# A four-layer hybrid decoder step on eight cores: returned tile first in the odd mixers, modulation weights streamed in column groups

## The chip, the cores and the metric

The kernel runs on one Trainium2 chip, on all 8 of its cores. Each core handles one prompt sequence of 2048 tokens and 16 short sequences of 8 tokens; the cores share no data while they run. The metric is the device time in microseconds (us) of the slowest core. Engines are named as in the profile: PE (TensorE, matmuls), PEld (its weight loads), DVE (VectorE), ACT (ScalarE), POOL (GpSimd), SP (SyncE, DMA issue only).

## The reference

`DEPTH` is 4 and `D_MODEL` 1024. Every layer first makes six modulation vectors from the conditioning vector, then runs a mixer and an MLP:

```python
c_act = jax.nn.silu(c)
for l in range(DEPTH):
    mod = (c_act @ w_ada[l] + b_ada[l]).reshape(n, N_MOD, D_MODEL)
    sh1, sc1, g1, sh2, sc2, g2 = (mod[:, i] for i in range(N_MOD))
    h = modulate(rmsnorm(x, norm_g[l, 0]), sh1, sc1)
    # even l: two convolution mixers; odd l: the gated mixer below
    x = x + g1[:, None, :] * y
    h = modulate(rmsnorm(x, norm_g[l, 1]), sh2, sc2)
    x = x + g2[:, None, :] * (jnp.square(jax.nn.relu(h @ w_ff1[l])) @ w_ff2[l])
```

The odd mixer (layers 1 and 3), and what it returns of v:

```python
z = jax.nn.gelu(h @ w_in + b_in)
u, v = jnp.split(z, 2, axis=-1)
v = layernorm(v, ln_v_g, ln_v_b)
s = jnp.einsum('hts,bnshd->bnthd', ws, vc) + b_s   # per chunk of 128 rows, lower-triangular ws
y = (u * s) @ w_out
return y, v[:, -t:]
```

Only the last 128 normalised rows of v of each sequence are returned: one tile of the prompt, and the tile that holds the 16 short sequences.

## The kernel before

**Layout.** Activations lie with channels on the 128 partitions and tokens along the free axis. The 2176 tokens of a core are two groups: b = 0 has 1152 (segments 0 and 1 of 512 tokens, segment 2 the 128 short-sequence tokens), b = 1 has 1024 (segments 0 and 1). Each layer runs the mixer of b = 0, of b = 1, then the MLP of b = 0 and of b = 1.

**Products.** `product` (L400 of its line) makes one output tile of 128 channels: 8 or 16 matmuls of 128 weights columns by 512 (or 128) tokens into one PSUM bank. The `Ring` `ps` gives out the eight banks, oldest first, out of an allowed set: `MAIN` is banks 0 to 4. A bank is given again when its reader is done.

**Weights.** 228 slots of 128 x 4096 stream through three SBUF buffers (`ring`). POOL issues each load (L1458) once PE has finished the slot that was in the buffer. `w_ada` of layers 1 to 3 takes 12 slots a layer; they lie in the MLP of b = 0 of the layer before, one behind each of the eight `f1` slots and each of the four `f2` slots with a = 0. Layer 0 has four of them at the start and eight in the first even mixer.

**Modulation (`ada`, L420).** With 17 conditioning vectors in `cT`, a slot gives four channel tiles: 4 x 8 matmuls, each with 128 x 128 weights of `w_ada` as the stationary side and 17 columns of `cT` moving. DVE adds the bias behind each slot (L946), and twice a layer makes 1 + scale times the norm's gain (L952, L956).

**Odd mixer.** `odd` in the PE program has two phases. In the v phase each tile of 128 tokens takes two banks of 512 v columns: a bias matmul (L560) and eight matmuls (L562). ACT applies gelu into a row buffer `vraw` (L860). DVE takes statistics of both halves (`rows_stats`, L1287) and aggregates them (L1308); POOL makes the root of the variance; DVE normalises into `vnb` (`rows_normed`, L1295) one tile later. Then the u phase: for each output tile j and segment, eight matmuls for u and up to four gate matmuls (`L581`) into a second bank, both out of all eight banks. DVE makes gate times u in two passes (L1327, L1333). The output projection follows, in `MAIN` banks.

**The returned tile** is the last one (tile 8 of b = 0, tile 7 of b = 1). It has a `vraw` buffer of its own, and `rows_returned` makes its two passes of 128 x 1024 with gain and offset (L1277, L1281). They stand in the u phase, at g = 0, segment 1, behind gates j = 0 and j = 2. SP loads gain and offset at the mixer's start and stores the rows behind L1281.

**Norm steps.** The norm of the other group runs in small steps inside these programs: `tick()` advances a generator by one step, which on DVE is one pass over 128 x 512 (L978) and on ACT one L731. `row_ticks` says how many steps lie behind each v tile, `gate_ticks` where they lie among the gates (b = 0: only at g = 1, every second j). On DVE the first step of a norm does no work.

Lines of the helpers: L385 column sums for norms, L463 the convolution of the even mixers (32 matmuls of 128 x 32 weights at four column positions), L705 squares for norms, L781 and L783 evictions, L1014 residual sums, L1358 squares in the MLP.

Of the kernel before, what the change touches and what calls it, by code (L numbers as in the profile page):

```python
# [49 lines left out]
def row_ticks(b, ti):  # L50

    if b == 0:
        return 0 if ti == 8 else 1 + ti % 2
    return 1 if ti < 5 else 0
# [122 lines left out]

def seg_of(ti):
    return ti // 4


def emit(nc, stack, known, final):
# [55 lines left out]
    cT = place("cT", (KC, 1 + NS), BF16)  # L238
# [121 lines left out]
    def prog_pe(pe):  # L360
# [52 lines left out]
        def ada(l, g, among=SIDE):  # L413
# [131 lines left out]
        def odd(b, l):  # L545
            o_, ni = l // 2, 2 * l
            seen["products"] = 0
            for ti in range(tiles_of(b)):
                seg = seg_of(ti)
                c0 = BASE[b] + ti * 128  # L550
                for g in range(2):
                    if ti == 0:
# [5 lines left out]
                    if g == 0 and ti % 4 == 0:  # L558
# [7 lines left out]
                    if ti == tiles_of(b) - 1:  # L566
# [31 lines left out]
        def ffn(b, l):  # L598
# [5 lines left out]
            for a in range(2):  # L604
                for g in range(4):
# [8 lines left out]
                    if with_ada:  # L614
                        ada(l + 1, 8 * a + g, among=(7,))
                    if before_odd and a == 1 and g < 3:
                        gate_sums(l // 2, g)
                for g, seg, oc in f2_order(b, l, a):
# [8 lines left out]
                    if seg == last(b) and oc == 1:  # L627
                        given_back.append(("f2", b, l, a, g))
                        if with_ada and a == 0:
                            ada(l + 1, 4 + g, among=(7,))  # L630

        pe.wait_ge(*at("cT"))
        ada(0, 0)
        pe.wait_ge(*at("ones"))
        for k in range(KC):
            square_sum(0, 0, 2, k, 7)
        ada(0, 1)
        ada(0, 2)
        for k in range(KC):
            square_sum(0, 0, 0, k, 0)  # L640
        ada(0, 3)
# [12 lines left out]
    def prog_act(act):  # L654
# [193 lines left out]
        def odd(b, l):  # L848
# [3 lines left out]
            for ti in range(tiles_of(b)):  # L852
                t, free = vraw.take(b, l, ti, among=(2,) if ti == tiles_of(b) - 1 else (0, 1))
                wait(free)
                if b == 0 and ti == 8:
                    act.wait_ge(*at("vbr", o_))
                for g in range(2):
# [4 lines left out]
                    if g:  # L862
                        tick(row_ticks(b, ti))
# [35 lines left out]
        act.activation(out=cT[:, :, :], in_=tmp_t[0][:, 0:KC * 17].rearrange("p (a b) -> p a b", b=17),  # L899
# [18 lines left out]
    def prog_dve(dve):  # L918
# [20 lines left out]
        def ada(l, g):  # L939
# [3 lines left out]
            if l and g == 6:  # L943
                dve.wait_ge(*at("h", 1, 2 * l - 1, 1, KC - 1))
# [829 lines left out]
```

## Time and profile before

| What | Value |
|---|---|
| median of 3 runs | 2980.97 us (2978.2 to 2981.73) |
| the profiled execution | 2978.23 us; span of its slowest core (core 6) 2976.6 us |
| spans of the 8 cores | 2960.9 to 2976.6 us |
| mean granted TensorE clock | 0.987 to 0.990 of full speed |
| PE busy | 2833.2 us, 95% of the span |
| DVE / ACT / POOL busy | 51% / 34% / 8% |

Busy time is the union of an engine's instructions. Starts and ends of matmuls in the trace overlap by some 0.15 us, since matmuls are pipelined, so costs are read from start to start. "Idle before" is the time in which the engine stood still ahead of a row, with the instruction that released it.

### The profile page before, as it was taken

Reading aid. Unit: us, or ns where it says so; the run is one execution under the profiler, and the core shown is the slowest. Engines: PE = TensorE matmul, PEld = TensorE weight load, DVE = VectorE, ACT = ScalarE, POOL = GpSimd, SP = SyncE. Lnnn points to the kernel's source line nnn. Section 1 sums busy time; section 2 is a strip of 40 time slices with the busy share of each in tenths; the row PEclk is TensorE's granted clock in tenths of the full one; section 3 lists DMA queues with packets and bytes.
Section 4 is the critical chain, followed back from the end, with each engine's and each line's share of the span. In section 5 each row is a group of like instructions: output and inputs, shape, how many; then the busy total and the mean of one; then the engine's idle time right before and its main releaser. Section 6 shows DMA issues by size and latency. Waiting matters only on the chain.

```text
span 2976.6 us, 49544 instructions; the slowest of 8 cores (2960.9 to 2976.6 us)
## 1 busy us (share of the span) xinstructions
PE 2833.2 (95%) x17337; PEld 1395.8 (47%) x17652; DVE 1512.7 (51%) x2718; ACT 1021.1 (34%) x1770; POOL 234.5 (8%) x412
## 2 busy tenths in 40 slices
PE   3888999999999999999999999999999999999998
PEld 2433455544445455554444445555444444555443
DVE  1464853352457872353336766334443878334433
ACT  3545450240234550332235435033223446132221
POOL 2101010000010110000001001000000110000000
PEclk8999999999999999999999999999999999999999
DMA  9856277733334467743445556774444354334643
GB/s 204 178 122 134 53 131 131 128 70 73 74 69 80 92 112 126 132 80 71 77 100 103 94 98 109 133 126 82 80 77 85 65 89 74 64 66 77 133 82 85
DMA packets 57609, 294.50 MB, mean 99 GB/s; under 512 B 7572, under 2 KB 20884, under 8 KB 26904
## 3 DMA queue, kind: packets, MB, share of 16 engines
q0 software_dynamic: 38736, 256.89, 48.9%
q1 hardware_dynamic: 18632, 34.42, 4.3%
q8 instruction: 148, 2.42, 0.3%
q14 instruction: 93, 0.76, 0.1%
HBM read 498.34 MB, written 13.24 MB: 172 GB/s over the span
## 4 chain that ended last, share of the span: by engine, by line
PE 78%; DVE 7%; issue 5%; DMA 5%; ACT 3%; SPq 1%; POOL 0%; DVEq 0%; ACTq 0%; POOLq 0%
PE ps L400 72%; DMA ring<-w_d 2%; PE ps L562 2%; DMA stk<-a4b 2%; PE ps L463 2%; DVE tmp L978 1%; PE ps L420 1%; SPq L1420 1%; DVE x L1014 1%; DVE tmp L1327 1%; ACT gat L781 1%; DVE gat L1043 0%; ACT h L731 0%; DVE stat L1287 0%; DMA stk<-a 0%
## 5 line engine op out<-in xcount | busy, mean ns | idle before, releaser
L400 PE MATMUL ps<-h,ring 128*128 128x512 bf16 (+1 forms) x7191 | 1381.8, 349 | 38.2 <-DMA ring<-w_d 15.9
L400 PEld LDWEIGHTS ps<-h,ring 128*128 128x128 bf16 x7360 | 657.6, 99 | 721.9 <-issue 61.4
L400 PE MATMUL ps<-fbuf,ring 128*128 128x512 bf16 (+1 forms) x5017 | 940.3, 346 | 6.4 <-DVE fbuf L1358 0.7
L781 ACT ACTIVATE gat<-ps 128x512 f32<-128x512 f32 (+1 forms) x720 | 376.2, 530 | 1042.8 <-PE ps L400 1011.2
L400 PEld LDWEIGHTS ps<-fbuf,ring 128*128 128x128 bf16 x5120 | 458.5, 98 | 484.2 <-issue 0.3
L1014 DVE SCALAR_TENSOR_TENSOR x<-ps,mods,x 128x512 f32<-128x512 f32 x384 | 287.9, 750 | 673.3 <-PE ps L400 659.6
L1358 DVE TENSOR_TENSOR fbuf<-gat 128x512 bf16<-128x512 f32 (+1 forms) x640 | 386.3, 615 | 442.4 <-ACT gat L781 434.7
L1458 POOL DMA_DIRECT2D ring<-w_d x228 | 123.7, 543 | 2476.5 <-PE ps L400 2316.3
L705 ACT ACTIVATE gat<-x 128x512 f32<-128x512 f32 (+1 forms) x286 | 161.1, 563 | 447.5 <-DVE x L1014 379.2
L400 PE MATMUL ps<-mo,ring 128*128 128x512 bf16 (+1 forms) x1254 | 240.6, 348 | 13.6 <-DVE tmp L1021 3.7
L978 DVE SCALAR_TENSOR_TENSOR tmp<-x,mods,rs 128x512 f32<-128x512 f32 x256 | 194.3, 768 | 59.9 <-ACT h L731 25.6
L731 ACT ACTIVATE h<-tmp,mods 128x512 bf16<-128x512 f32 x256 | 182.3, 718 | 81.3 <-DVE tmp L978 79.1
L400 PEld LDWEIGHTS ps<-mo,ring 128*128 128x128 bf16 x1280 | 115.1, 98 | 136.5 <-issue 18.2
L562 PE MATMUL ps<-ring,h 128*128 128x512 bf16 x532 | 127.5, 379 | 0.5
L463 PE MATMUL ps<-stk,wconv 128*32 128x512 bf16 (+3 forms) x1280 | 69.1, 360 | 23.4 <-DMA stk<-a4b 15.1
L420 PE MATMUL ps<-cT,ring 128*128 128x17 bf16 x1536 | 46.5, 171 | 39.2 <-DMA ring<-w_d 38.8
L562 PEld LDWEIGHTS ps<-ring,h 128*128 128x128 bf16 x544 | 53.2, 98 | 63.7
L746 ACT ACTIVATE sq<-ps,colT 128x512 bf16<-128x512 f32 (+1 forms) x80 | 44.9, 622 | 95.1 <-PE ps L463 60.8
L783 ACT ACTIVATE gat<-ps,colT 128x512 f32<-128x512 f32 (+1 forms) x80 | 48.9, 619 | 62.6 <-PE ps L400 45.4
L1043 DVE TENSOR_TENSOR rs<-rs,gat 128x512 f32<-128x512 f32 (+1 forms) x108 | 64.1, 594 | 0.0
L420 PEld LDWEIGHTS ps<-cT,ring 128*128 128x128 bf16 x1536 | 44.1, 96 | 42.7 <-issue 41.9
L1287 DVE BATCH_NORM_STATS2 stat<-vraw 128x6 f32<-128x512 f32 x68 | 46.7, 689 | 32.3 <-ACT vraw L860 31.9
(104 smaller groups left out, 1153.8 us busy)
## 6 DMA issues: line engine op xcount, KB each, us to landing
ring<-w_d POOLq DMA_DIRECT2D x228, 1024.0 KB, 9.9
y_d<-x SPq DMA_DIRECT2D x6, 1024.0 KB, 5.3
stk<-a4b SPq DMA_DIRECT2D x32, 135.0 KB, 7.9
stk<-a SPq DMA_DIRECT2D x32, 135.0 KB, 13.3
x<-x_d POOLq DMA_DIRECT2D x2, 2048.0 KB, 25.0
x<-x_d SPq DMA_DIRECT2D x2, 2048.0 KB, 19.9
stk<-a SPq DMA_DIRECT2D x16, 144.0 KB, 7.7
stk<-a4b POOLq DMA_DIRECT2D x16, 135.0 KB, 5.2
```

The costliest lines, as they stand in the source:

```text
L400: mm = pe.matmul(t[:, 0:n], wt[:, tile * nk + k, :], src[:, k, c0:c0 + n], start=(k == 0), stop=(k == nk - 1))
L420: mm = pe.matmul(t[:, oc * 17:(oc + 1) * 17], wt[:, oc * 8 + k, :], cT[:, k, :], start=(k == 0), stop=(k == KC - 1))
L463: mm = pe.matmul(t[32 * j:32 * j + 32, c0:c0 + n], wconv[0:rows, (p * 4 + j) * 8 + m, :], s[0:rows, j, 4 * m * st:4 * m * st + n], start=( ...
L562: mm = pe.matmul(t[:, :], h[:, k, c0:c0 + 128], wt[:, 4 * k:4 * k + 4, :].rearrange("p a b -> p (a b)"), start=False, stop=(k == KC - 1))
L705: act.activation(out=t[:, 0:n], in_=x_t[b, seg][:, k, :], func=AF.Square).then_inc(*inc("sqf", b, ni, seg, k))
L731: act.activation(out=h[:, k, c0:c0 + n], in_=t[:, 0:n], func=AF.Identity, bias=msc(l, 3 * w, k)).then_inc(*inc("h", b, ni, seg, k))
L781: act.activation(out=t[:, 0:n], in_=bank[:, 0:n], func=func).then_inc(*inc(name, *key))
L978: dve.scalar_tensor_tensor(out=t[:, 0:n], in0=x_t[b, seg][:, k, :], scalar=msc(l, 3 * w + 1, k), in1=r[:, 0:n], op0=ALU.mult, op1=ALU.mult ...
L1014: dve.scalar_tensor_tensor(out=x_t[b, seg][:, k, :], in0=t[:, 0:n], scalar=msc(l, m, k), in1=x_t[b, seg][:, k, :], op0=ALU.mult, op1=ALU.a ...
L1043: dve.tensor_tensor(out=acc[:, 0:n], in0=acc[:, 0:n], in1=s[:, 0:n], op=ALU.add).then_inc(*inc("sqa", b, ni, seg, k))
L1358: dve.tensor_tensor(out=fbuf[b][:, c, o:o + n], in0=r[:, 0:n], in1=r[:, 0:n], op=ALU.mult).then_inc(*inc("f", b, l, 16 * a + c, seg))
L1458: pool.dma_start(out=wslot(*W[i])[:, :, :].rearrange("p a b -> p (a b)"), in_=w_d[SLOTS.index(slot_name(W[i]))]).then_inc(*inc("wfull%d" % ...
```

## The change

Two things, which share no code.

**Odd mixers.** `tile_order` puts the returned tile first, on PE, ACT, DVE and POOL. Its two passes move from the u phase into the v phase, behind the sixth and the seventh tile. `row_ticks` is by position now: for b = 0 it holds eleven steps (2, 2, 1, 2, 2, 1, 1, 0, 0), before it held twelve (1, 2, 1, 2, 1, 2, 1, 2, 0); for b = 1 five as before, one tile later. At g = 0, segment 1 DVE has gates alone.

**Modulation.** For layers 1 to 3 and the first four slots of layer 0 (40 slots of 48), `ada_wide` takes the place of `ada`: the stationary side is 32 columns of `cT` (17 and zeros), the weights move, 512 columns a matmul, four matmuls at column positions 0, 32, 64 and 96. A slot holds 256 rows of `w_ada` for 2048 outputs, so 8 matmuls do its work, and four slots add up in one bank. Behind the fourth slot DVE transposes the bank in blocks of 32 x 32 into an `ln` buffer and adds the bias in two passes (`ada_group`). Slot sizes, slot order and the numbers of loads are as before.

```diff
 def row_ticks(b, ti):
     if b == 0:
-        return 0 if ti == 8 else 1 + ti % 2
-    return 1 if ti < 5 else 0
+        return (2, 2, 1, 2, 2, 1, 1, 0, 0)[ti]
+    return 1 if 0 < ti < 6 else 0
...
+def wide(l, g):
+
+    return l > 0 or g < 4
...
+def tile_order(b):
+
+    return [tiles_of(b) - 1] + list(range(tiles_of(b) - 1))
...
-    cT = place("cT", (KC, 1 + NS), BF16)
+    cT = place("cT", (KC, 32), BF16)
...
+        def ada_wide(l, g, bank):
+
+            q, s = g // 4, g % 4
+            if s == 0:
+                t, free = ps.take("adaw", l, q, among=(bank,))
+                wait(free)
+            t = ps.tiles[bank]
+            pe.wait_ge(*wfull("ada", l, g))
+            wt = wslot("ada", l, g)
+            given_back.append(("ada", l, g))
+            for kk in range(2):
+                for j in range(4):
+                    mm = pe.matmul(t[32 * j:32 * j + 32, :], cT[:, 2 * s + kk, :],
+                                   wt[:, 16 * kk + 4 * j:16 * kk + 4 * j + 4, :].rearrange("p a b -> p (a b)"),
+                                   start=(s == 0 and kk == 0), stop=(s == 3 and kk == 1), tile_position=(0, 32 * j))
+            mm.then_inc(*inc("adak", l, g))
...
-            for ti in range(tiles_of(b)):
+            tiles = tile_order(b)
+            for ti in tiles:
...
-                    if g == 0 and ti % 4 == 0:
+                    if g == 0 and (ti == tiles[0] or ti % 4 == 0):
                         pe.wait_ge(*at("h" if seg < 2 else "hs", b, ni, seg, KC - 1 if seg < 2 else 1))
...
                     if with_ada:
-                        ada(l + 1, 8 * a + g, among=(7,))
+                        ada_wide(l + 1, 8 * a + g, 7)
...
+        def ada_group(l, q):
+
+            t = ps.use("adaw", l, q, free=("adat", l, q))
+            u, free = lnr.take("ada", l, q)
+            lnr.use("ada", l, q, free=("modsw", l, 2 * q + 1))
+            wait(free)
+            dve.wait_ge(*at("adak", l, 4 * q + 3))
+            dve.transpose(out=u[:, :], in_=t[:, :]).then_inc(*inc("adat", l, q))
...
+            for m in (2 * q, 2 * q + 1):
+                c, r = C_BADA + l * 48 + 8 * m, mrow(l, m)
+                dve.tensor_tensor(out=mods[:, r:r + 8, :], in0=u3[:, 8 * (m % 2):8 * (m % 2) + 8, 0:17],
+                                  in1=colT[:, c:c + 8].unsqueeze(2).to_broadcast([128, 8, 17]),
+                                  op=ALU.add).then_inc(*inc("modsw", l, m))
...
-            for ti in range(tiles_of(b)):
+            tiles = tile_order(b)
+            for i, ti in enumerate(tiles):
                 rows_stats(b, l, ti, 0)
-                if ti:
-                    rows_normed(b, l, ti - 1)
+                if i:
+                    rows_normed(b, l, tiles[i - 1])
...
-                tick(row_ticks(b, ti))
-            rows_normed(b, l, tiles_of(b) - 1)
+                tick(row_ticks(b, i))
+                if i in (5, 6):
+                    rows_returned(b, l, i - 5)
+            rows_normed(b, l, tiles[-1])
...
-                        if g == 0 and seg == 1 and oc % 2 == 0:
-                            rows_returned(b, l, oc // 2)
-                        elif oc % 2 == 0 and gate_ticks(b, g, seg, oc):
+                        if oc % 2 == 0 and gate_ticks(b, g, seg, oc):
                             tick()
...
-                    if with_ada:
-                        ada(l + 1, 8 * a + g)
+                    if with_ada and g == 3:
+                        ada_group(l + 1, 2 * a)
...
+        pool.memset(cT[:, :, 17:32], 0.0)
```

The first place is DVE in the v phase of b = 0, layer 1, from the sixth tile's aggregate to the eighth tile's (x is the residual of the other group, so L978, now L1027, is a norm step). Before:

```order
L1308 BN_AGGR stat<-stat 128x2
L978 SCALAR_TENSOR_TENSOR tmp_73<-x_46,mods,rs_78 128x512
L978 SCALAR_TENSOR_TENSOR tmp_74<-x_46,mods,rs_78 128x512
L1287 BN_STATS stat<-vraw_95 128x6
L1295 TENSOR_SCALAR vnb<-vraw_96,stat 128x1024
L1287 BN_STATS stat<-vraw_95 128x6
L1308 BN_AGGR stat<-stat 128x2
L978 SCALAR_TENSOR_TENSOR tmp_73<-x_47,mods,rs_79 128x512
```

Of the change:

```order
L1358 BN_AGGR stat<-stat 128x2
L1027 SCALAR_TENSOR_TENSOR tmp_73<-x_47,mods,rs_79 128x512
L1326 SCALAR_TENSOR_TENSOR vraw_100<-vraw_100,stat,lng 128x1024
L1336 BN_STATS stat<-vraw_96 128x6
L1344 TENSOR_SCALAR vnb<-vraw_95,stat 128x1024
L1336 BN_STATS stat<-vraw_96 128x6
L1358 BN_AGGR stat<-stat 128x2
L1027 SCALAR_TENSOR_TENSOR tmp_74<-x_47,mods,rs_79 128x512
L1330 SCALAR_TENSOR_TENSOR vraw_100<-vraw_100,stat,lnb 128x1024
```

The two passes over the returned rows (L1326, L1330) stand here now, each behind one norm step. The second place is DVE at g = 0 of the same mixer, gates j = 0 (segment 1) to j = 3. Before:

```order
L1327 SCALAR_TENSOR_TENSOR tmp_74<-ps,colT,gadd 128x512
L1333 TENSOR_TENSOR mo_51<-tmp_74,gat_77 128x512
L1277 SCALAR_TENSOR_TENSOR vraw_100<-vraw_100,stat,lng 128x1024
L1327 SCALAR_TENSOR_TENSOR tmp_73<-ps,colT,gadd 128x512
L1333 TENSOR_TENSOR mo_51<-tmp_73,gat_75 128x512
L1327 SCALAR_TENSOR_TENSOR tmp_74<-ps,colT,gadd 128x512
L1333 TENSOR_TENSOR mo_51<-tmp_74,gat_76 128x512
L1281 SCALAR_TENSOR_TENSOR vraw_100<-vraw_100,stat,lnb 128x1024
L1327 SCALAR_TENSOR_TENSOR tmp_73<-ps,colT,gadd 128x512
L1333 TENSOR_TENSOR mo_51<-tmp_73,gat_77 128x512
```

Of the change:

```order
L1379 SCALAR_TENSOR_TENSOR tmp_73<-ps,colT,gadd 128x512
L1385 TENSOR_TENSOR mo_51<-tmp_73,gat_77 128x512
L1379 SCALAR_TENSOR_TENSOR tmp_74<-ps,colT,gadd 128x512
L1385 TENSOR_TENSOR mo_51<-tmp_74,gat_75 128x512
L1379 SCALAR_TENSOR_TENSOR tmp_73<-ps,colT,gadd 128x512
L1385 TENSOR_TENSOR mo_51<-tmp_73,gat_76 128x512
L1379 SCALAR_TENSOR_TENSOR tmp_74<-ps,colT,gadd 128x512
L1385 TENSOR_TENSOR mo_51<-tmp_74,gat_77 128x512
```

Gates follow each other without anything between. The third place is PE in the MLP of b = 0, layer 0, from one `f1` slot to the next with its modulation slot between (ring buffers 53 to 55 are the three weight buffers). Before:

```order
L400 MATMUL ps<-h,ring_54 128x512 x64
L400 MATMUL ps<-h,ring_54 128x128 x32
L420 MATMUL ps<-cT,ring_55 128x17 x32
L400 MATMUL ps<-h,ring_53 128x512 x64
L400 MATMUL ps<-h,ring_53 128x128 x32
```

Of the change:

```order
L410 MATMUL ps<-h,ring_54 128x512 x64
L410 MATMUL ps<-h,ring_54 128x128 x32
L446 MATMUL ps<-ring_55,cT 32x512 x8
L410 MATMUL ps<-h,ring_53 128x512 x64
L410 MATMUL ps<-h,ring_53 128x128 x32
```

32 short matmuls became 8 long ones at the same place, with the operands' sides swapped.

## Rows read from the trace of the kernel before

**Rows 1.** The page, core 6: busy time of the engines.

```profile
PE 2833.2 (95%) x17337; PEld 1395.8 (47%) x17652; DVE 1512.7 (51%) x2718; ACT 1021.1 (34%) x1770; POOL 234.5 (8%) x412
```

**Rows 2.** Waits: engine, line, releaser, us in total, times, longest.

```profile
PE ps L581 <- DVE tmp L1327: 5.0, 4, 1.9
...
DVE stat L1287 <- ACT vraw L860: 31.9, 19, 5.3
```

**Rows 3.** Timeline of PE, layer 3, b = 0, v phase: start, us, instruction.

```profile
2296.14 0.38 PE L560 MATMUL ps<-vbr,onesM 128*128 128x512 bf16 x1
...
2298.09 0.38 PE L560 MATMUL ps<-vbr,onesM 128*128 128x512 bf16 x1
```

**Rows 4.** Timeline of PE, the u phase behind it, up to the projection.

```profile
2341.33 0.22 PE L581 MATMUL ps<-wsTs,vnb 128*128 128x128 bf16 x1
...
2343.05 0.22 PE L581 MATMUL ps<-wsTs,vnb 128*128 128x128 bf16 x1 [0.55 <-DVE tmp L1327]
...
2345.70 0.26 PE L581 MATMUL ps<-wsTs,vnb 128*128 128x128 bf16 x1 [1.92 <-DVE tmp L1327]
2346.32 3.04 PE L400 MATMUL ps<-h,ring 128*128 128x512 bf16 x7 [0.35 <-issue]
2349.19 0.39 PE L581 MATMUL ps<-wsT,vnb 128*128 128x128 bf16 x4
...
2367.00 14.65 PE L400 MATMUL ps<-mo,ring 128*128 128x512 bf16 x78 [1.76 <-DVE tmp L1327]
```

**Rows 5.** Timeline of DVE, the same mixer.

```profile
2300.47 0.69 DVE L1287 BATCH_NORM_STATS2 stat<-vraw 128x6 f32<-128x512 f32 x1 [4.74 <-ACT vraw L860]
...
2331.48 0.81 DVE L1295 TENSOR_SCALAR vnb<-vraw,stat 128x1024 bf16<-128x1024 f32 x1 [1.21 <-POOL stat L1468]
2332.21 0.74 DVE L1327 SCALAR_TENSOR_TENSOR tmp<-ps,colT,gadd 128x512 f32<-128x512 f32 x1
...
2339.50 1.28 DVE L1277 SCALAR_TENSOR_TENSOR vraw<-vraw,stat,lng 128x1024 f32<-128x1024 f32 x1
2340.70 0.74 DVE L1327 SCALAR_TENSOR_TENSOR tmp<-ps,colT,gadd 128x512 f32<-128x512 f32 x1
...
2344.81 0.74 DVE L1327 SCALAR_TENSOR_TENSOR tmp<-ps,colT,gadd 128x512 f32<-128x512 f32 x1
```

**Rows 6.** Windows of 1 us, PE alone: length, busy (instructions), granted clock, DMA share, GB/s.

```profile
2346.00:2347.00 1.00, 0.69 (x2) 0.50 0.95 180
...
2366.00:2367.00 1.00, 0.00 (x0) 1.00 0.00 0
```

**Rows 7.** Timeline of POOL in the MLP of b = 0, layer 0: weight loads issued.

```profile
423.17 0.53 POOL L1458 DMA_DIRECT2D ring<-w_d  x1 [15.08 <-PE ps L400]
423.97 0.53 POOL L1458 DMA_DIRECT2D ring<-w_d  x1 [0.27 <-issue]
439.58 0.53 POOL L1458 DMA_DIRECT2D ring<-w_d  x1 [15.09 <-PE ps L400]
...
587.52 0.53 POOL L1458 DMA_DIRECT2D ring<-w_d  x1 [15.30 <-PE ps L400]
603.12 0.53 POOL L1458 DMA_DIRECT2D ring<-w_d  x1 [15.07 <-PE ps L400]
```

**Rows 8.** Timeline of PE in that MLP: the modulation slot.

```profile
438.88 0.96 PE L420 MATMUL ps<-cT,ring 128*128 128x17 bf16 x32
```

**Rows 9.** Timeline of PE in the even mixer, layer 2, b = 1: convolution between products.

```profile
1743.25 1.91 PE L463 MATMUL ps<-stk,wconv 128*32 128x512 bf16 x32
1745.09 5.35 PE L400 MATMUL ps<-h,ring 128*128 128x512 bf16 x23
1750.38 1.91 PE L463 MATMUL ps<-stk,wconv 128*32 128x512 bf16 x32
```

**Rows 10.** The load issued at 555.28 us (issue to landing); window 500 to 640 us, all engines.

```profile
DMA to landing us min/median/max: 15.6/15.6/15.6
...
500.00:640.00 140.00, 138.81 (x987) 74.54 (x1004) 56.40 (x115) 39.32 (x80) 7.40 (x14) 1.00 0.60 108
```

More of the change, by code:

```diff
@@ L551, in odd @@
                 for g in range(2):
-                    if ti == 0:
+                    if ti == tiles[0]:
                         pe.wait_ge(*wfull("ov", b, l, g))
@@ L565, in odd @@
                     behind()
-                    if ti == tiles_of(b) - 1:
+                    if ti == tiles[-1]:
                         given_back.append(("ov", b, l, g))
@@ L851, in odd @@
             act.wait_ge(*full(*done))
-            for ti in range(tiles_of(b)):
-                t, free = vraw.take(b, l, ti, among=(2,) if ti == tiles_of(b) - 1 else (0, 1))
+            for i, ti in enumerate(tile_order(b)):
+                t, free = vraw.take(b, l, ti, among=(2,) if i == 0 else (0, 1))
                 wait(free)
-                if b == 0 and ti == 8:
+                if b == 0 and i == 0:
                     act.wait_ge(*at("vbr", o_))
@@ L1379, in ffn @@
                             norms.append(norm(b, 2 * l + 2, (0,)))
-                    if with_ada and a == 0 and seg == last(b) and oc == 1:
-                        ada(l + 1, 4 + g)
+                    if with_ada and a == 0 and (g, seg, oc) == (3, last(b), 1):
+                        ada_group(l + 1, 1)
                 if late:
@@ L1389, in prog_dve @@
         dve.wait_ge(*at("colload"))
-        for g in range(3):
-            ada(0, g)
         norms.append(norm(0, 0, (2, 0)))
         tick(2)
-        ada(0, 3)
+        ada_group(0, 0)
         finish(norms)
@@ L1432, in released, with last_product @@
         def released(t):
+            if t[0] == "ada" and wide(*t[1:]):
+                return at("adak", *t[1:])
+            return full(*last_product(t))
+        def last_product(t):
             if t[0] == "ada":
@@ L1456, in load @@
                 if before:
[L1457 removed]
+                    pool.wait_ge(*released(before))
                 pool.dma_start(out=wslot(*W[i])[:, :, :].rearrange("p a b -> p (a b)"),
@@ L1462, in row_roots @@
         def row_roots(b, l):
-            for ti in range(tiles_of(b)):
+            for ti in tile_order(b):
                 pool.wait_ge(*at("vvar", b, l, ti))
@@ L1669, in lay_slot @@
     kind, l, g = name[0], name[1], name[-1]
+    if kind == "ada" and wide(l, g):
+        q, s = g // 4, g % 4
+        w = f["w_ada"][l][256 * s:256 * s + 256, 2048 * q:2048 * q + 2048].reshape(2, 128, 16, 4, 32)
+        return np.transpose(w, (1, 0, 3, 2, 4)).reshape(128, 4096)
     if kind == "ada":
```

46 lines of the change are left out of this document (25 added, 21 removed).

## The prediction, on record before the changed kernel ran

> **What bounds the kernel now.** I read the page first: PE is busy for 2833.2 us, 95% of the span [rows 1]. So a change pays in two ways only: it makes PE's own work shorter, or it removes a place where PE stands still. I then read who waits for whom. PE waits four times at a gate matmul for DVE's gate pass, 5.0 us in all [rows 2]. All four lie in the odd mixers of b = 0, two in each. The timelines of PE and DVE show how such a wait comes about, the windows what TensorE's clock does there, and the timelines of the MLP and of the convolution what a modulation slot costs PE now and what it will cost.
>
> **The pace of PE.** Nine matmuls of 512 columns take 2298.09 - 2296.14 = 1.95 us, so 0.216 us each [rows 3]. An MLP slot of b = 0 without a modulation slot takes 603.12 - 587.52 = 15.60 us [rows 7]. It holds 64 such matmuls (13.8) and 32 of 128 columns, so these take 0.056 us each.
>
> **Part one: the odd mixer of b = 0.** Call a u product and its gate a unit. Each unit takes two of eight banks, so the gate of unit n needs the first gate pass (L1327) of unit n - 4 on DVE. At g = 0 there are twelve units, 0 to 7 of 512 tokens and 8 to 11 of 128. PE needs 1.95 us for a long unit (nine paces) and 9 x 0.056 = 0.50 for a short one.
> DVE starts unit 0 at 2332.21 and the first returned pass at 2339.50, five units later: 1.46 us a unit. A returned pass takes 2340.70 - 2339.50 = 1.20 us [rows 5]. Check: 2332.21 + 7 x 1.46 + 2 x 1.20 = 2344.83 for unit 7, and the row has 2344.81. PE has run ahead meanwhile: its gate of unit 10 waits 0.55 us, that of unit 11 waits 1.92 us and comes at 2345.70, 0.15 behind the end of unit 7's pass. Then come 0.35 us of idle time and a product that takes 2.87 us from start to start instead of 1.73 [rows 4], because the granted clock is 0.50 there, so 1.2 instead of 2.4 GHz [rows 6]. Before that PE had stood nearly still for some 2.7 us. The gate of unit 12 comes at 2349.19.
> With the change the two returned passes are gone from here. Let d be the delay of DVE's first gate against now. Unit 7's pass starts at 2332.21 + 10.22 + d, ends 0.74 later, and PE may go at 2343.32 + d. PE wants gate 11 at 2341.33 + 3 x 0.50 = 2342.83. The gate of unit 12 follows 0.05 + 1.73 us behind it.
> d comes from the v phase. There DVE gains two returned passes (+2.40) and loses two norm steps of 0.65 each: one goes to the first tile, into the 4.74 us in which DVE waits for ACT anyway [rows 5], one goes behind, to g = 1. That is +1.10 if no wait shrinks. But DVE waits for ACT's gelu 19 times, 31.9 us in all [rows 2]; four of these are the long ones at a second tile, and the rest, near 12 us, are short ones behind norm steps, besides waits for POOL's root (1.21 at the last tile [rows 5]). A returned pass needs nothing from ACT or POOL and stands exactly where such a wait stands. Walking through the nine tiles by the new order with these durations I get d = 0.2. I take 0.2 and keep -0.3 to 1.1.
> With d = 0.2: gate 11 at 2343.52, gate 12 at 2345.30, against 2349.19. PE gains 3.9 us. With PE's stand now 0.7 us instead of 2.7, I expect no fall of the clock; at the end of this phase PE stands 1.76 us and the clock stays at 1.00 [rows 4, 6]. With d = 1.1 the gain is 3.0, and with the fall of the clock and the idle bit behind it (1.14 + 0.35) still there it is 1.5. With d = -0.3 it is 4.4.
> Behind it, at g = 1, DVE needs 2 x 1.46 + 0.65 = 3.57 us for two units and a norm step, PE 3.90. DVE enters g = 1 about 1.4 us behind PE's gate 12, now 0.5; it regains 0.33 per pair, 1.3 over the eight long units. So the wait of 1.76 us ahead of the projection [rows 4] stays, within 0.3. The eleventh step moved behind lies after unit 22, while the projection's first bank belongs to unit 21: it costs nothing. Layer 1 has the same two waits, so 2 x 3.9 = **7.8 us** (3.0 to 8.8).
> b = 1: none of the four waits is there, so PE gains nothing. Its v phase gets both passes too, and DVE's first gate may come 1 to 2 us later; How much PE has in hand I read off b = 0: its gate of unit 4 comes at 2341.33 - 0.67 - 3 x 1.95 = 2334.8 and unit 0 frees the bank at 2332.21 + 0.74 + 0.15 = 2333.1, so 1.7 us. Each us beyond that would cost one. I put 0. That PE's first v tile now needs the norm of the last segment costs nothing either: for b = 1 this norm ends at the start of the projection of b = 0, which takes 8 x 8 x (2 x 0.216 + 0.056) = 31 us from 2367.00 on, and the v tiles come behind it. The store of the rows starts 20 us earlier and nobody waits for it.
>
> **Part two: the modulation slots.** With such a slot the load of the same kind is issued every 439.58 - 423.17 = 16.41 us, without it every 15.60 [rows 7]. So one slot costs PE **0.81 us** net, though its row shows 0.96 [rows 8]. 32 matmuls: 0.025 us each.
> The new slot: eight matmuls of 512 columns, four at a time at four column positions. The convolution does the same: 32 matmuls of 128 x 32 weights. From one to the next it takes 1750.38 - 1743.25 = 7.13 us, with 24 products' matmuls between (the row shows 23, one record is missing), 24 x 0.216 = 5.18 [rows 9]. So a convolution costs 1.95 us: eight passes of four matmuls (1.73) and 0.22 for going over and back. The new slot then costs 2 x 0.216 + 0.22 = 0.65 us, and saves 0.16. Over the 36 slots in the MLPs: **5.7 us**. Bounds: 0.22 hides wholly (0.38 saved) or more than that shows (0).
> The Trainium skill, page TensorE: Matmul & The Clock Gate, section on packing small matmuls, gives a speed-up of 3.07 for four tiles; by that estimate the slot costs 8 x 0.216 / 3.07 = 0.56 us and the part brings 9.0 us instead of 5.7. The same page, in its section on LDWEIGHTS, has a weight load take its columns over 1.2 GHz, 27 ns for 32 columns. Eight of these in the open would add 0.21 us to the slot, and the part would lose 1.8 us; the convolution's 32 loads leave only 0.22 us in all above its passes [rows 9], so I hold them hidden.
> DVE: a transpose of 128 x 512 is in no row. Nearest is a pass that reads PSUM, 0.74 [rows 5]; I take 0.7 and keep 0.5 to 1.5. With two bias passes it comes once per four slots, where DVE is busy 56.4 of 140 us [rows 10], ahead of residual sums whose products last 3.5 us each with five banks. Hidden. Without that cover it would be 9 x 2 us. The Trainium skill, page Vector Engine (DVE) Microarchitecture Reference, section 3.8, has the 32 x 32 transpose sustain one element per cycle and lane.
> The four slots at the start wait for their own loads before and after; I put 0, within 0.5.
> **What could take it back:** the loads. In the MLP of b = 0 a pair of loads is in flight. The second is issued at 423.97 and its weights are wanted when the modulation slot that begins at 438.88 is done, some 15.9 us later [rows 7, 8]. The longest landing of that MLP is 15.6 us [rows 10]. The margin of 0.3 becomes 0.15. Most landings are shorter, so I take off 0.5 us for a few late ones.
>
> **Sum.** 7.8 + 5.7 - 0.5 = 13.0 us. The profiled execution took 2978.2 us, so it becomes 2965.2. The median of the runs shown lies 2.8 above it, and I forecast **2968 us**.
>
> **Rivals.**
> 1. The modulation part gives nothing: the loads of the pair land 0.16 us or more too late, or weight loads show. For it: the margin of 0.3 us, on the slowest core. Against: the convolution, and most landings. Time: 2981.0 - 7.8 = 2973. Chance 0.13.
> 2. The v phase gives the delay on: d is 1.1 and the clock still falls, so 1.5 us a mixer. 3.0 + 5.7 - 0.5 = 8.2, time 2973. For it: two double steps follow each other now (tiles four and five). Chance 0.13.
> 3. Both halves fall short, 3 us in all: 2978. Chance 0.10.
> 4. The changeover hides wholly: 0.38 x 36 = 13.7 instead of 5.7, time 2960. Chance 0.04.
> 5. Slower: the column matmuls don't run side by side when the moving side comes from the weight buffers. Then a slot costs 8 x 0.216 + 0.22 = 1.95 us, 1.14 more than now; 36 x 1.14 - 7.8 = +33, time 3014. It decides once a slot costs over 0.81 + 7.8 / 36 = 1.03 us. Against: the convolution streams four different operands side by side. Chance 0.04 with all else that is slower.
> The forecast itself, 10 to 16 us less, has 0.56.
>
> **How the numbers follow.** The range reaches from 2961 to 2976: it holds the forecast's own spread and rivals 1 and 2, and leaves out 3, 4 and 5 (0.18). 0.2%, about what a measurement of this kernel can tell from no change, is 6 us. Forecast, rival 4 and most of 1 and 2 are beyond it: faster 0.84. Rival 3 and the rest of 1 and 2: same 0.12. Slower 0.04.
>
> **What would show it.** In the profile after: the waits of PE for the gate pass fall from 5.0 to some 1.5 us; no window at 0.50 at the end of g = 0; DVE's first gate 0.2 us later against PE's u phase than now; the wait ahead of the projection still near 1.8 us. In the MLP of b = 0 loads of a kind 16.25 us apart. If the modulation slot's rows take 1.7 us the matmuls are serial; if PE shows waits for the ring in the MLPs, rival 1 holds.

## The result, and the profile of the changed kernel

The changed kernel took 2968.08 us (median of 7 runs, 2967.36 to 2972.71) against 2981.73 of the kernel before on the same chip (7 runs). The ratio is 0.9969, 95% interval 0.9958 to 0.9979, so 9.2 us less (6.3 to 12.5). The ratio compares undisturbed executions alone; three of the seven of the kernel before (3223.07 us and more) were disturbed. The forecast was 2968 us and 13 us less: the time lies where it was put, the gain by the ratio lies just below the 10 to 16 us of the forecast itself, with an interval that reaches into them. The profiled execution took 2967.71 us; its slowest core is 5, span 2966.2. The first line below is the page's busy time, to be held against [rows 1]; below it stand the waits of PE from 230 us on (engine, line, releaser, us in total, times, longest).

```profile
PE 2846.0 (96%) x16692; PEld 1366.3 (46%) x16692; DVE 1515.7 (51%) x2708; ACT 1023.3 (35%) x1770; POOL 239.8 (8%) x413
```

```profile
PE ps L410 <- DMA ring<-w_d: 4.2, 5, 1.4
...
PE ps L609 <- DVE tmp L1379: 1.0, 2, 0.6
```

PE's waits for the gate pass (now L1379; the gate matmul is L609, a product L410) fell from 5.0 us in four [rows 2] to 1.0 in two. New are five waits for the weight ring. The timeline of PE in the same mixer as [rows 4], and PE alone in one window as in [rows 6]:

```profile
2332.98 0.22 PE L609 MATMUL ps<-wsTs,vnb 128*128 128x128 bf16 x1
...
2335.40 0.22 PE L609 MATMUL ps<-wsTs,vnb 128*128 128x128 bf16 x1 [0.58 <-DVE tmp L1379]
2335.63 1.89 PE L410 MATMUL ps<-h,ring 128*128 128x512 bf16 x8
2337.35 0.39 PE L609 MATMUL ps<-wsT,vnb 128*128 128x128 bf16 x4
...
2354.94 1.24 PE L410 MATMUL ps<-mo,ring 128*128 128x512 bf16 x5 [1.54 <-DVE tmp L1379]
```

```profile
2335.00:2336.00 1.00, 0.59 (x3) 1.00 1.38 238
```

From the gate of unit 8 (2332.98) to that of unit 12 (2337.35) it takes 4.37 us instead of 7.86: 3.49 less. Gate 11 waits 0.58 us, the clock stays at 1.00, and the wait ahead of the projection is still there, 1.54 (before 1.76 on core 6, 1.54 or 1.55 on six of the others). DVE's timeline, against [rows 5]:

```profile
2315.56 1.28 DVE L1330 SCALAR_TENSOR_TENSOR vraw<-vraw,stat,lnb 128x1024 f32<-128x1024 f32 x1
...
2323.57 0.81 DVE L1344 TENSOR_SCALAR vnb<-vraw,stat 128x1024 bf16<-128x1024 f32 x1 [1.20 <-POOL stat L1521]
2324.30 0.75 DVE L1379 SCALAR_TENSOR_TENSOR tmp<-ps,colT,gadd 128x512 f32<-128x512 f32 x1
...
2334.51 0.75 DVE L1379 SCALAR_TENSOR_TENSOR tmp<-ps,colT,gadd 128x512 f32<-128x512 f32 x1
```

Counted from the mixer's first v product, DVE's first gate now stands at 42.98 (before 42.54) and unit 7's pass at 53.19 (before 55.14). In layer 1 they stand at 42.62 and 52.83 (before 42.55 and 55.15).

The modulation slot in the MLP of b = 0 (PE, then POOL's issue of a pair of loads), against [rows 7, 8]; last one of the ten transposes on DVE, the one at the start of the program (their median is 0.71 us):

```profile
521.99 0.61 PE L446 MATMUL ps<-ring,cT 128*32 128x512 bf16 x8
```

```profile
506.35 1.09 POOL L1511 DMA_DIRECT2D ring<-w_d  x2 [15.16 <-PE ps L410]
522.61 1.09 POOL L1511 DMA_DIRECT2D ring<-w_d  x2 [15.16 <-PE ps L410]
538.86 1.09 POOL L1511 DMA_DIRECT2D ring<-w_d  x2 [15.16 <-PE ps L410]
```

```profile
43.20 0.72 DVE L985 STREAM_TRANSPOSE ln<-ps 128x512 f32<-128x512 f32 x1 [1.38 <-PE ps L446]
```

The pairs lie 16.26 and 16.25 us apart, against 15.60 without a slot, so a slot costs 0.65 us net.

Times of whole executions scatter by several us, and so does the first even mixer, whose length hangs on its transfers (143.8 us in the mean over the cores before, 3.3 us of spread from core to core). So I also cut the profiled executions into stages, at the first weight load of each kind of work on PE, and took the mean over the eight cores of each. The columns "after" and "forecast" give the difference to before:

| stage | before, us | after, us | forecast |
|---|---|---|---|
| up to the first product | 47.7 | +1.2 | 0, within 0.5 |
| odd mixer b = 0, u phase, layers 1 and 3 | 42.1, 41.7 | -3.9, -3.5 | -3.9 each |
| odd mixer b = 1, u phase, layers 1 and 3 | 31.4, 31.4 | +0.7, +0.2 | 0 |
| nine stages of MLPs with 36 slots | 595.1 | -4.8 | -5.7 + 0.5 |
| first even mixer, b = 0 | 143.8 | +1.6 | 0 |

The third line was not foreseen. Where it comes from shows on POOL's queue, which issues the weight loads (core 5, layer 1, b = 1); below it PE:

```profile
995.14 0.56 POOL L1521 TENSOR_TENSOR stat<-stat,mhalf 128x1 f32<-128x1 f32 x1
997.69 0.22 POOL L1518 TENSOR_SCALAR stat<-stat 128x1 f32<-128x1 f32 x1 [1.99 <-DVE stat L1358]
998.06 0.57 POOL L1521 TENSOR_TENSOR stat<-stat,mhalf 128x1 f32<-128x1 f32 x1
998.58 1.64 POOL L1511 DMA_DIRECT2D ring<-w_d  x2
```

```profile
1010.59 1.89 PE L410 MATMUL ps<-h,ring 128*128 128x512 bf16 x8 [1.41 <-DMA ring<-w_d]
```

The pair's buffers came free with the end of the v phase (993.2), but the loads stand behind the last tile's root, and that waits for DVE. They go out 5.4 us behind the end of the v phase. Before the change it was 3.2 (core 6, end of the v phase at 996.5; below POOL the product on PE that wants the first of the pair):

```profile
999.17 0.57 POOL L1468 TENSOR_TENSOR stat<-stat,mhalf 128x1 f32<-128x1 f32 x1
999.69 1.64 POOL L1458 DMA_DIRECT2D ring<-w_d  x2
```

```profile
1012.27 1.89 PE L400 MATMUL ps<-h,ring 128*128 128x512 bf16 x8
```

The landings of the two pairs, from issue, in us; first the change, then before:

```profile
DMA to landing us min/median/max: 11.8/14.2/16.6
```

```profile
DMA to landing us min/median/max: 10.2/12.7/15.2
```

### The profile page after: what moved, and what is told of

It is laid out like the page before. It is cut to its first block, busy times and chain, and to the rows that moved or that the text cites. A ratio compares the mean times of both kernels' runs of the same rounds, so it can differ in the third digit from the quotient of the medians.

```text
span 2966.2 us, 47892 instructions; the slowest of 8 cores (2954.9 to 2966.2 us)
## 1 busy us (share of the span) xinstructions
PE 2846.0 (96%) x16692; PEld 1366.3 (46%) x16692; DVE 1515.7 (51%) x2708; ACT 1023.3 (35%) x1770; POOL 239.8 (8%) x413
## 4 chain that ended last, share of the span: by engine, by line
PE 78%; DMA 7%; DVE 5%; issue 5%; ACT 3%; SPq 1%; POOL 1%; DVEq 0%; ACTq 0%; POOLq 0%
PE ps L410 73%; DMA ring<-w_d 5%; DMA stk<-a4b 2%; PE ps L590 2%; PE ps L490 2%; SPq L1468 1%; DVE tmp L1027 1%; DVE x L1063 1%; ACT gat L809 1%; DVE stat L1336 1%; PE ps L446 1%; PE ps L395 0%; ACT h L759 0%; DMA stk<-a 0%; DVE gat L1092 0%
## 5 line engine op out<-in xcount | busy, mean ns | idle before, releaser
L410 PE MATMUL ps<-h,ring 128*128 128x512 bf16 (+1 forms) x7360 | 1394.7, 349 | 28.2 <-DMA ring<-w_d 11.3
L410 PEld LDWEIGHTS ps<-h,ring 128*128 128x128 bf16 x7360 | 656.3, 98 | 730.6 <-issue 68.0
L410 PE MATMUL ps<-fbuf,ring 128*128 128x512 bf16 (+1 forms) x5120 | 948.3, 347 | 1.4 <-DMA ring<-w_d 0.8
L410 PEld LDWEIGHTS ps<-fbuf,ring 128*128 128x128 bf16 x5120 | 458.4, 98 | 491.8 <-issue 8.0
L410 PE MATMUL ps<-mo,ring 128*128 128x512 bf16 (+1 forms) x1280 | 243.0, 349 | 11.5 <-DVE tmp L1070 3.9
L1027 DVE SCALAR_TENSOR_TENSOR tmp<-x,mods,rs 128x512 f32<-128x512 f32 x256 | 189.4, 748 | 59.8 <-ACT h L759 22.8
L410 PEld LDWEIGHTS ps<-mo,ring 128*128 128x128 bf16 x1280 | 115.1, 98 | 136.7 <-issue 18.5
L446 PE MATMUL ps<-ring,cT 128*32 128x512 bf16 x320 | 26.1, 405 | 34.8 <-DMA ring<-w_d 34.8
L1092 DVE TENSOR_TENSOR gat<-gat,gat 128x512 f32<-128x512 f32 (+1 forms) x96 | 59.3, 618 | 0.5 <-ACT gat L733 0.5
```

The source lines that it names most:

```text
L410: mm = pe.matmul(t[:, 0:n], wt[:, tile * nk + k, :], src[:, k, c0:c0 + n], start=(k == 0), stop=(k == nk - 1))
L1027: dve.scalar_tensor_tensor(out=t[:, 0:n], in0=x_t[b, seg][:, k, :], scalar=msc(l, 3 * w + 1, k), in1=r[:, 0:n], op0=ALU.mult, op1=ALU.mult ...
L1092: dve.tensor_tensor(out=acc[:, 0:n], in0=acc[:, 0:n], in1=s[:, 0:n], op=ALU.add).then_inc(*inc("sqa", b, ni, seg, k))
```

## The experiments

Times are medians; the ratio is to the kernel before on the same chip. "Stage" is the cut above, the mean over eight cores.

**e1: the modulation part alone.** The change with its mixer part undone:

```diff
-        return (2, 2, 1, 2, 2, 1, 1, 0, 0)[ti]
+        return 0 if ti == 8 else 1 + ti % 2
...
-    return [tiles_of(b) - 1] + list(range(tiles_of(b) - 1))
+    return list(range(tiles_of(b)))
```

> The kernel before with the modulation part alone; tiles, norm steps and returned passes as before. Theory (read from the trace of the change): 36 slots in the MLPs bring 0.65 us of PE in place of 0.81, 5.7 us less some late loads, so each MLP of b = 0 gets 1.6 to 1.9 us shorter, 4.8 in all; about 1.2 us is lost ahead of the first h product, because the transpose and two bias passes now follow the last of the four first slots on DVE. Net 3 to 4 us less, 0.999 of before. Rival 1: the modulation part gives nothing or costs (the gain of the whole is the mixers' alone): no change or slower, MLPs of b = 0 as long as before.

Measured: 2969.87 us, ratio 0.9976 (0.9966 to 0.9987), so 7.1 us less (3.9 to 10.1) where 3 to 4 were expected. The nine MLP stages are 4.85 us shorter, as with the whole change (4.8). The u phases of b = 0, whose code is as before, are 1.4 and 0.2 us shorter too, for the reason that follows, and the first even mixers, which scatter, 3.7 and 1.6. The start did not lose 1.2 us: the first product comes at 47.7 as before. b = 1 keeps its 31.4 us, and no core waits for the ring there.

This run also shows something of the clock. Its mixers are those of before, and at gate 11 PE stands alike in all of them. Here are two cores in layer 3, for each PE's timeline at gate 11 and PE alone in a window of that stand (for core 0 also in the next one); first core 1, then core 0:

```profile
2325.26 0.22 PE L609 MATMUL ps<-wsTs,vnb 128*128 128x128 bf16 x1 [1.92 <-DVE tmp L1377]
2325.49 1.89 PE L410 MATMUL ps<-h,ring 128*128 128x512 bf16 x8
```

```profile
2324.20:2325.20 1.00, 0.00 (x0) 1.00 0.00 0
```

```profile
2330.61 0.27 PE L609 MATMUL ps<-wsTs,vnb 128*128 128x128 bf16 x1 [1.92 <-DVE tmp L1377]
2331.22 3.19 PE L410 MATMUL ps<-h,ring 128*128 128x512 bf16 x7 [0.34 <-issue]
```

```profile
2329.60:2330.60 1.00, 0.00 (x0) 0.64 0.75 156
2330.60:2331.60 1.00, 0.65 (x2) 0.50 1.15 107
```

Within the same stand of 1.92 us the clock falls on one core and not on the other. Over 16 mixers (eight cores, two layers) it is two groups: nine u phases of 40.2 to 40.6 us, seven of 41.5 to 43.4. So the fall costs 1.3 to 2.9 us where it comes, mostly 1.7. In the profiled execution of before it came in all 16.

**e2: the mixer part alone.** The kernel before with the mixer part of the change; modulation slots as before.

> The kernel before with the mixer part alone; modulation slots narrow as before. Theory: the u phases of the odd mixers of b = 0 get 3.5 to 3.9 us shorter each, 7.4 in all; those of b = 1 get 0 to 1.6 us longer each, because the two weight loads behind the last root on POOL's queue are issued about 2.2 us later against the last v product and their landing ends a wait of PE. Net 6 to 7 us less, 0.9977 of before. Rival: the u phase of b = 1 grows by a wait for a gate pass on DVE, not for a load; then the loss is the same on all cores and no wait for the ring shows there.

Measured: 2971.59 us, ratio 0.9985 (0.9975 to 0.9995). The u phases of b = 0 are 4.2 and 3.5 us shorter. Those of b = 1 are 1.1 longer in layer 1 and unchanged in layer 3; the 1.1 comes from a wait for the ring of 1.2 to 2.2 us on four cores, none on the others. On core 7 the clock fell behind the wait of 2.16 us, and the phase is 4.0 longer. PE waits for no gate pass there. The two parts' ratios give 7.1 and 4.5 us, the whole 9.2; their intervals are 3 us wide each way, so they add up only within that.

**e3: the four first slots narrow again.**

```diff
-    return l > 0 or g < 4
+    return l > 0
...
-        ada_wide(0, 0, 4)
+        ada(0, 0)
```

> The change with the four first modulation slots in the narrow form again (the 36 in the MLPs stay wide). Theory: the first h product comes about 1.2 us earlier than with the change (47.7 instead of 48.9 us, mean of the cores), all else as with the change: 1 us less in all, below what the times can tell. Rival: the first slots' form doesn't matter, the loads set the start: first h product at 48.9, no difference.

Measured: 2964.45 us, ratio 0.9963 (0.9950 to 0.9977), which can't be told from the change. The first product comes at 47.8 us, which looks like my theory. It is not: with the wide form it came at 47.7 in e1 and at 47.6 in e4. What belongs to the form is the stretch from the fourth slot to the first product: 5.97 us in the mean of the five kernels with narrow slots, 6.35 in the eight with wide ones. 0.4 us, then. The rest of the 1.2 lies ahead of the fourth slot, where the slots' loads set the pace; that their landing makes it is likely, but not shown.

**e4: loads ahead of the last root.**

```diff
             for ti in tile_order(b):
+                if b and ti == tile_order(b)[-1]:
+                    load(2)
                 pool.wait_ge(*at("vvar", b, l, ti))
```

> The change with one thing moved on POOL's queue: in the odd mixers of b = 1 the pair of weight loads is issued ahead of the last tile's root, not behind it. Theory: the loads go out some 2.5 us earlier against the last v product, the wait of PE for the ring in the u phase of b = 1 (1.4 and 1.1 us on the slowest core) is gone on every core, and the u phase is 31.3 us again: 0.9 us less in the mean over cores, up to 2.5 on the slowest. Rival: PE would wait for DVE's gate pass instead, because DVE starts 2 us later; the phase stays at 32.1 us with another releaser.

Measured: 2960.55 us, ratio 0.9951 (0.9939 to 0.9964); its interval overlaps that of the change, so what follows is read from the stages. POOL's timeline on core 5, end of the v phase at 982.1:

```profile
984.57 1.63 POOL L1511 DMA_DIRECT2D ring<-w_d  x2
986.61 0.22 POOL L1520 TENSOR_SCALAR stat<-stat 128x1 f32<-128x1 f32 x1 [0.41 <-DVE stat L1358]
```

The loads go out 2.4 us behind the end of the v phase instead of 5.4. The u phases of b = 1 are 31.36 us on every core, in both layers, as before the change, and no core waits for the ring or for a gate pass there. The root still waits 0.41 us for DVE (in the change 1.99), so issuing the loads fills a part of that wait and costs nothing where it now stands.

**e5: the returned passes of b = 0 back among the gates.**

```diff
-                if i in (5, 6):
+                if b == 1 and i in (5, 6):
                     rows_returned(b, l, i - 5)
...
+                        if b == 0 and g == 0 and seg == 1 and oc % 2 == 0:
+                            rows_returned(b, l, oc // 2)
```

> The change with the two returned passes of b = 0 back among the gates of g = 0; tile order, the eleven norm steps and all of b = 1 as in the change. Theory: the passes are what PE waited for; DVE starts its gates about 0.5 to 1 us earlier but pays 2.4 us for them before unit 7, so the gate of unit 12 comes only 0.5 to 1 us earlier than before the change; the waits of PE for the gate pass are back (1 to 2 us in a mixer), and so is the window at 0.50; the u phases are 2.7 to 3.3 us longer than in the change, 6 us in all. Rival: tile order and the step moved behind bring the gain; then the u phases stay within 1 us of the change's 38.2.

Measured: 2968.59 us, ratio 0.9968 (0.9958 to 0.9979). My theory fell. The u phases are 39.3 and 38.6 us against 38.2 and 38.2: moving the passes is worth 1.1 and 0.4 us. DVE's first gate comes at 40.94 us, 1.6 earlier than before the change, and unit 7's pass at 53.54 in layer 3, 53.90 in layer 1. PE's waits at gate 11 are back, 1.45 us in layer 1 and 1.10 in layer 3, but the clock stays at 1.00 in all 16 mixers. PE on core 5, layer 3:

```profile
2328.11 0.22 PE L609 MATMUL ps<-wsTs,vnb 128*128 128x128 bf16 x1 [1.10 <-DVE tmp L1379]
```

So most of the gain comes from what is left of the mixer part.

**e6: twelve steps.** One more in the table, at the eighth tile: `(2, 2, 1, 2, 2, 1, 1, 1, 0)`.

> The change with twelve norm steps in the v phase of b = 0 in place of eleven (one more at the eighth tile). Theory: each us that DVE is later at its first gate costs PE one us at the gate of unit 12; a step is 0.65 us, so each u phase of b = 0 gets 0.65 us longer, 1.3 in all. Rival: the step fills a wait of DVE for ACT or POOL there; no change. Second rival: the stand of PE becomes long enough for the clock to fall; 1.8 us or more a mixer.

Measured: 2970.78 us, ratio 0.9971 (0.9961 to 0.9981). In layer 3 the first rival holds at g = 0: DVE's first gate stays at 42.94, unit 7's pass at 53.15. Only later, behind unit 18, DVE is 0.35 us late, and the u phase is 0.35 longer. In layer 1 the first gate comes at 42.94 too, 0.3 later than in the change, and the u phase is 0.1 longer. The second rival came in one mixer of 16: on core 2 PE stood 2.28 us ahead of layer 3's projection, the clock fell there, and the projection took 33.56 us instead of 31.88.

**e7: passes of a slot doubled.**

```diff
-            for kk in range(2):
+            for n, kk in enumerate((0, 0, 1, 1) if l else (0, 1)):
```

> The change with each of the two passes of a modulation slot in the MLPs issued twice in a row, so that 16 matmuls of 512 columns stand where 8 did; the sums of the modulation are then doubled. Theory: a pass of four costs 0.216 us and the going over and back 0.22 once, so a slot gets 0.43 us longer, 36 x 0.43 = 15.6 us in all, less up to 2 for late loads that are late no more. Rival 1: what lies above the passes is weight loads in the open, so it doubles too: 0.65 a slot, 23.4 us. Rival 2: the four do not run side by side: 1.7 us a slot, 62 us.

Measured: 2982.26 us, ratio 1.0013 (1.0003 to 1.0023). POOL's timeline in the MLP of layer 0 (core 1):

```profile
506.42 0.53 POOL L1511 DMA_DIRECT2D ring<-w_d  x1 [15.16 <-PE ps L410]
...
523.10 0.53 POOL L1511 DMA_DIRECT2D ring<-w_d  x1 [15.16 <-PE ps L410]
```

16.68 us apart, 0.43 more than with eight matmuls: two passes at 0.216, and the going over and back was paid already. The nine MLP stages grow by 14.1 us against the change, 0.39 a slot. Where no load is late, six of them grow by 0.43 a slot and the first of each MLP by 0.28 to 0.37. The weight-load rival (0.65) and the serial one (1.7) fall.

**e8: loads ahead of the root, and no norm step between the short units.**

```diff
-    return g == 1 if b == 0 else not (g == 0 and seg == 1)
+    return g == 1 and seg < 2 if b == 0 else not (g == 0 and seg == 1)
```

> The change with the pair of loads ahead of the last root in b = 1, and with the two norm steps of b = 0 that lie between the short units of g = 1 left to the projection. Theory: DVE is 1.3 us earlier at unit 21, so the wait of 1.54 us ahead of the projection falls to 0.2 to 0.5 and each u phase of b = 0 gets 1.0 to 1.3 us shorter, 2 to 2.6 below the variant with the loads alone. Rival: the wait was for ACT's part of these units (0.33 us of DVE's time there), or the steps come back as waits in the projection; then the gain is below 0.5 us.

Measured: 2963.63 us, ratio 0.9956 (0.9942 to 0.9969). The u phases of b = 0 are 37.6 and 37.5 us, 0.6 and 0.7 shorter than in e4: half of what I expected. That is one step of 0.65 us, and only one of the two lies ahead of unit 21, whose bank the projection takes. The stages behind grow by nothing that can be told. The times of e4 and e8 can't be told apart.

**e9: the table of steps alone.** The kernel before with one line changed.

```diff
-        return 0 if ti == 8 else 1 + ti % 2
+        return (2, 2, 1, 2, 2, 1, 1, 0, 0)[ti]
```

> The kernel before with one line changed: the norm steps in the v phase of b = 0 stand as 2, 2, 1, 2, 2, 1, 1, 0, 0 in place of 1, 2, 1, 2, 1, 2, 1, 2, 0. Tile order, the returned passes among the gates, b = 1 and the modulation slots as before. Theory (from e5): the table brings the earlier start by itself; DVE's first gate comes 40.9 us after the first v product instead of 42.5, unit 7's pass at 53.5 instead of 55.1, TensorE's clock does not fall at gate 12, and each u phase of b = 0 is 39 us instead of 41.7 to 42: 5.5 to 6 us less in all. Rival: the returned tile's place is needed too; then the first gate comes at 41.5 or later and the u phases stay above 40.

Measured: 2972.96 us, ratio 0.9976 (0.9953 to 0.9999). The first gate comes at 40.94 us, unit 7's pass at 53.54, and the u phases are 38.7 and 38.6 us on all cores, where 39 were expected: 3.4 and 3.1 shorter, where the whole mixer part brings 3.9 and 3.5. DVE at the end of the v phase (core 3), against the end of [rows 5]:

```profile
2323.76 0.81 DVE L1295 TENSOR_SCALAR vnb<-vraw,stat 128x1024 bf16<-128x1024 f32 x1 [0.60 <-POOL stat L1468]
2324.49 0.69 DVE L1287 BATCH_NORM_STATS2 stat<-vraw 128x6 f32<-128x512 f32 x1
2325.28 0.21 DVE L1308 BATCH_NORM_AGGREGATE stat<-stat 128x2 f32<-128x12 f32 x1
2326.69 0.81 DVE L1295 TENSOR_SCALAR vnb<-vraw,stat 128x1024 bf16<-128x1024 f32 x1 [1.21 <-POOL stat L1468]
2327.42 0.74 DVE L1327 SCALAR_TENSOR_TENSOR tmp<-ps,colT,gadd 128x512 f32<-128x512 f32 x1
```

DVE now waits 0.60 us for the root of the last tile but one, where two steps used to stand. PE's gate 11 in that run waits 1.10 us, and the clock stays at 1.00 in all 16 mixers.

**e10: the order alone.** The kernel before with `tile_order` of the change, old steps, old place of the passes.

> The kernel before with the returned tile first in the v phases of both b, and nothing else: twelve steps in the old places, returned passes among the gates. Theory: the order only renames tiles, DVE's first gate stays at 42.5 us and the u phases at 40.5 to 42: no change. Rival (of e9): the order brings a part; the first gate comes 0.5 us or more earlier and each u phase is 1 us or more shorter.

Measured: 2982.2 us, ratio 0.9992 (0.9966 to 1.0018). First gate at 42.54, u phases at 41.9 and 41.5 (before 42.1 and 41.7), with the stand of 1.92 us in all 16 mixers and the fall of the clock in 15: the order by itself does nothing. It only lets the passes be moved.

**e11: as e8, with the steps of the second segment gone too** (`g == 1 and seg < 1`).

> The change with the pair of loads ahead of the last root in b = 1, and with the norm steps of b = 0 at g = 1 left only to the first segment; the four behind it (two at the second segment, two at the short units) go to the projection. Theory: DVE is 1.2 us earlier at unit 21 than in e8, the wait ahead of the projection falls from 1.2 us to 0.2 or less, and each u phase of b = 0 is 37.0 to 36.5 us against 37.5 in e8. Rival: the steps are missing later, the norm ends after the projection and the v products of b = 1 wait for it; then the next stage grows by what was gained.

Measured: 2962.99 us, ratio 0.9935 (0.9908 to 0.9962). The u phases are 37.15 and 37.35 us, and PE still waits ahead of the projection:

```profile
2351.13 1.24 PE L410 MATMUL ps<-mo,ring 128*128 128x512 bf16 x5 [0.72 <-DVE tmp L1379]
```

That is 0.5 and 0.2 us better than e8, less than expected; the v phases of b = 1 behind it are as long as before. e4, e8 and e11 are faster than the kernel before; their intervals overlap each other and that of the change, so their times rank none of them. By these stages e11 is the shortest.

## Why the prediction was right, and where it was wrong

**The wait chain in the u phase of b = 0: right.** The arithmetic gave unit 7's pass as the releaser of gate 11. With the measured delay d = 0.44 instead of 0.2 it puts that gate at 2343.76, and the row 2335.40 is 2343.75 on the scale of before (8.35 us apart at gate 8). The gain was 3.49 us where 3.9 stood; 0.24 of the difference is d, 0.17 that gate 12 comes 1.95 behind gate 11 and not 1.78. That is layer 3; in layer 1 d was 0.07 and the u phase is 3.9 us shorter. Why the two layers differ by 0.35 us at DVE's first gate stays open: in e3, with the same mixers, both have the earlier one. As forecast, the clock did not fall and the wait ahead of the projection stayed.

**What brings that gain: the term was right, its cause was not.** I wrote that the two returned passes are gone from the gates, and set the whole gain against them. e5 against the change shows that moving them brings little: 2.40 us leave the gates, and in layer 3 2.04 come back as d (40.94 to 42.98 us), in layer 1 1.7. So 0.4 to 0.7 us of the two passes fell into waits of DVE, where my d = 0.2 needed 0.9. What brings most of the gain is the table of steps. I had that as two lost steps, 1.30 us. It brought 1.60 us at the first gate, and 2.04 - 1.60 is the d of 0.44: that d came out near 0.2 is luck in part. Because PE's stand gets shorter with the table, the fall of the clock is gone too (mostly 1.7 us where it comes, e1); DVE's 1.6 and the clock's 1.7 are, within 0.2, the 3.4 and 3.1 us of e9. No run moves the passes and keeps the old table, so what they would bring by themselves is not shown. That one step moved behind "costs nothing" holds: e8 takes away the steps behind units 20 and 22 and gains no more than one step is worth.

**b = 1: wrong.** "PE has 1.7 us in hand" looked at PE's gates and DVE alone. I followed the delayed DVE to its matmuls and not to POOL, whose root waits for DVE's statistics, with two weight loads queued behind it. The last root came 2.2 us later, as an estimate of 2.4 from the two passes would have said. Before, the loads went out 3.2 us behind the end of the v phase, the first of the pair landed 10.2 us later and was wanted 15.8 behind that end (1012.27), so 2.4 us were in hand. On core 5 of the change 2.2 went to the delay and 1.6 to a slower landing (11.8), which leaves the wait of 1.4. It costs 0.9 us in the mean over the cores and 2.9 on core 5 (u phases of 32.93 and 32.65 us instead of 31.36), the slowest, which sets this execution's time. Undoing only that (e4) brings it all back.

**The modulation slots: the cost right, the sum over the slots a little too high.** 0.65 us a slot was measured as forecast from the convolution, and e7 shows its two parts: passes of 0.216 us and 0.22 once. Where no load is late, the nine stages take 589.4 us (cores 1, 3, 4 and 6) against 594.7 before (cores 0, 1, 3 and 5): 5.3 us less, not 5.7. Six stages bring 0.65 each, the full saving of four slots, but the first stage of each MLP only 0.45 to 0.48. In each of these PE has a wait for an eviction of ACT that was not there before (0.30, 0.16 and 0.30 us on core 1). Late loads cost 0.9 us in the mean over the cores, 0.45 before, so they take off the 0.5 that was forecast; on core 5 they cost 3.0. The mean comes to 4.8, and 4.7 to 5.3 in the other runs that have the slots wide, against 5.7 less 0.5. The Trainium skill, page TensorE: Matmul & The Clock Gate, section on packing small matmuls, gives the factor of 3.07 for four row tiles, where the change has four column tiles; the prediction's estimate from it was 0.56 us a slot and 9.0 us in all. The measurement decides for 0.65 and 5. By the same page's section on LDWEIGHTS a load of 32 columns takes 27 ns, and the prediction's estimate was 0.21 us a slot if eight of them stood in the open. In e7 eight more matmuls cost 0.43 us, their passes alone, so none stand in the open.

**The start: within its bound.** 0.4 us by the comparison of thirteen kernels, where 0 within 0.5 stood. Most of the 1.2 us of the first profile did not come again in the other kernels with wide slots, and I had taken it for the change's.

**DVE's transpose: right.** 0.71 us where 0.7 was taken; two bias passes of 0.3 behind it; hidden in the MLPs.

**The sum.** 7.8 + 5.7 - 0.5 - 0 stood; the stages give 7.4 + 4.8 - 0.4 - 0.9 = 10.9, measured were 9.2 (6.3 to 12.5). That the median came within 0.1 us of 2968 is luck: the gain was 2 to 4 us less than forecast, and executions of the changed kernel lie 5 us apart. The rivals did not happen. Of the second, the delay came to 0.07 and 0.44 us, not 1.1, and the clock never fell in 16 mixers of the change.

## What to carry to other kernels

When a step delays an engine, follow every queue that waits for it, also one whose own work is tiny: here two weight loads stood behind POOL's 0.6 us root and went out 5.4 us after their buffers came free; issued ahead of it (2.4 us) they gave back what the change had lost there. When a change has several parts that all point the same way, price each alone by its own line: here one line of a table alone brought nearly nine tenths of the gain at b = 0, the moved passes little on top of it, the order nothing. And read a small loss at the start or in a stage ruled by transfers over many runs before it is put down to the change.

## What the runs showed of the hardware

Four column positions side by side cost one matmul's time: a pass of four 128 x 32 by 512 columns took 0.216 us and the going over and back 0.22 us once, whether two or four passes stood between (0.65 and 1.08 us) or the eight of the convolution (1.95). At gate 11, where PE stood 0.6 us and, 0.7 us later, 1.92 us, TensorE's granted clock fell to 0.50 in 16 of 16 mixers of the kernel before, in 15 of 16 in e10 and in 7 of 16 in e1. With 1.45 and 1.10 us at that gate it fell in none (e5 and e9, 16 mixers each). Ahead of the projection of b = 0 the change stood 1.54 to 2.01 us, and the clock stayed at 1.00 in all 16. The Trainium skill, page TensorE: Matmul & The Clock Gate, section "What's actually happening", says that the gate's look at the engine's activity does not start with the kernel, so that the same kernel meets it at different points; the two groups of e1 fit that, but no run here shows that it is their cause. A DVE transpose of 128 x 512 in fp32 from PSUM took 0.71 us, about as long as an elementwise pass of that size (0.69 to 0.75).
